# Attention output projections as three products of rounded parts

## The edit

The branch weights become five split units of 1 MB, two of them for `sw`. The outputs are split as well: ScalarE writes their rounded part, VectorE the rest (`outputs_rest`), and VectorE, not ScalarE, now releases the bank. The roundings and subtractions of the units get places in the lists of ScalarE and VectorE, and TensorE takes the first piece of branch 2 behind the sixth softmax and its last piece behind the last transposes. The output units move one slot on.

```diff
+BRANCH_UNITS = (0, 1, 2, 2, 3)
+DENSE += [("br", i, HALF) for i in range(len(BRANCH_UNITS))]
 DENSE += [("out", i, HALF) for i in range(4)]
...
+LAST_DENSE = [max(n for n in range(N_DENSE) if n % 4 == s) for s in range(4)]
...
-                        sp.wait_ge(*DENSE_DONE[L, N_DENSE - 4 + s])
+                        sp.wait_ge(*DENSE_DONE[L, LAST_DENSE[s]])
...
-                    if 1 <= i <= 12:
+                    if i:
                         rounds(L, 15 + i)
...
-                    dst = OTS[BRANCH[kind]][:, :, b * P:b * P + P]
+                    dst = OTS_HI[BRANCH[kind]][:, :, b * P:b * P + P]
+                    filled(se, at(L, J_OX[n]))
                     src = PS[J_OX[n][0]][:, 0:tiles * P].rearrange("p (a n) -> p a n", a=tiles)
...
+                    act(dst, src, ACT.Copy, scale=SUBG if kind == "df" else 0.5).then_inc(outputs_rounded, 1)
...
                     if n == 5:
-                        rounds(L, DENSE_AT["out", 0])
+                        rounds(L, DENSE_AT["br", 3])
...
+                rounds(L, DENSE_AT["br", 4], DENSE_AT["out", 0])
+                half_outputs(5)
                 rounds(L, DENSE_AT["out", 1])
-                half_outputs(5)
                 for i in range(4):
                     se.wait_ge(merged2_ready, L * 4 + i + 1)
...
                     if n == 5:
+                        subtracts(L, DENSE_AT["br", 3])
                         gated(1)
...
-                        if n == 5:
-                            subtracts(L, DENSE_AT["out", 0])
                         ve.wait_ge(df_rstd_ready, L * 2 + b + 1)
...
+                def outputs_rest(n):
+
+                    kind, b = SOFT[n] if n >= 0 else ("sb", None)
+                    job = J_OX[n] if n >= 0 else J_SBX[0]
+                    own = slice(0, T) if n < 0 else slice(b * P, b * P + P)
+                    hi, lo = [v[BRANCH[kind]][:, :, own] for v in (OTS_HI, OTS_LO)]
+                    tiles = BRANCH_TILES[BRANCH[kind]]
+                    width = tiles * (T if n < 0 else P)
+                    ve.wait_ge(outputs_rounded, L * 7 + n + 2)
+                    stt(lo, PS[job[0]][:, 0:width].rearrange("p (a n) -> p a n", a=tiles), SUBG if kind == "df" else 0.5, hi,
+                        ALU.mult, ALU.subtract).then_inc(*free(job))
...
                 for n in range(6):
-                    if n < 4:
-                        subtracts(L, 20 + 2 * n)
+                    subtracts(L, 20 + 2 * n)
+                    if n == 4:
+                        subtracts(L, 29)
+                    outputs_rest(n - 1)
                     outputs(n)
...
-                gated(2)
+                subtracts(L, DENSE_AT["br", 4])
+                gated(2, range(3))
+                outputs_rest(5)
+                gated(2, [3])
+                subtracts(L, DENSE_AT["out", 0])
...
-                    w = raw_unit("br", j, kn)
+                    own = [split_unit("br", u, 2, D) for u, of in enumerate(BRANCH_UNITS) if of == j]
                     for i in some:
                         ps = take(J_BR[j][i])
                         for a in range(2):
-                            last = project(J_BR[j][i], ps[:, a * T:(a + 1) * T], w, (2 * i + a) * P,
-                                           lambda k: OTS[j][:, k, :], kn=kn)
+                            cut = slice((2 * i + a) * P, (2 * i + a + 1) * P)
+                            for k in range(kn):
+                                w_hi, w_lo = own[k // 2]
+                                last = three(ps[:, a * T:(a + 1) * T], OTS_HI[j][:, k, :], OTS_LO[j][:, k, :],
+                                             w_hi[:, k % 2, cut], w_lo[:, k % 2, cut], k == 0, k == kn - 1)
...
                         branch(1, range(4))
-                        branch(2, (0,))
                     outputs(n)
-                branch(2, (1, 2, 3))
+                branch(2, range(3))
                 turn_outputs(5)
+                branch(2, (3,))
                 branch(3, range(4))
```

More of the change, by code:

```diff
@@ L54 @@
 DENSE += [("gate", i, HALF) for i in range(16)]
-DENSE += [("br", i, n * D) for i, n in enumerate(BRANCH_TILES)]
+BRANCH_UNITS = (0, 1, 2, 2, 3)
+DENSE += [("br", i, HALF) for i in range(len(BRANCH_UNITS))]
 DENSE += [("out", i, HALF) for i in range(4)]
@@ L58 @@
 DENSE_AT = {(what, i): n for n, (what, i, _) in enumerate(DENSE)}
-N_SPLIT = N_DENSE - len(BRANCH_TILES)
+LAST_DENSE = [max(n for n in range(N_DENSE) if n % 4 == s) for s in range(4)]
 DENSE_WIDTH = sum(w for _, _, w in DENSE)
@@ L471, in build_program @@
         merged2_rounded = sem("merged2_rounded")
+        outputs_rounded = sem("outputs_rounded")
         branch_gated = sem("branch_gated")
@@ L816, in split_number @@
         def split_number(L, n):
-            return L * N_SPLIT + (n if n < DENSE_AT["br", 0] else n - len(BRANCH_TILES))
+            return L * N_DENSE + n
         MOE_SLOTS = [s for s in range(4)]
@@ L841, in build_program @@
                 elif what == "br":
-                    job = J_BR[i][3]
+                    job = J_BR[BRANCH_UNITS[i]][3]
                 else:
@@ L924, in build_program @@
         ROT = region(6144, 4, P)
-        OTS = [region(8192, 2, T), region(8704, 2, T), region(9216, 4, T), region(10240, 2, T)]
+        ots_hi = HID_LO[:, :, :].rearrange("p f n -> p (f n)")[:, 8192:10752].rearrange("p (k n) -> p k n", n=T)
+        OTS_HI = [ots_hi[:, 0:2, :], ots_hi[:, 2:4, :], ots_hi[:, 4:8, :], ots_hi[:, 8:10, :]]
+        above = W_HI[:, :, :].rearrange("p a n -> p (a n)")
+        sb_keys_too = HT_HI[:, :, :].rearrange("p k n -> p (k n)")[:, 14592 - 11264:15104 - 11264]
+        OTS_LO = [v.rearrange("p (k n) -> p k n", n=T) for v in
+                  (above[:, 0:512], sb_keys_too, above[:, 16128 - 15360:17152 - 15360], above[:, 18176 - 15360:18688 - 15360])]
         MQT = region(10752, MLA_HEADS, T)
@@ L1570, in half_outputs @@
                     tiles = OUT_HEADS[kind] // 2
-                    dst = OTS[BRANCH[kind]][:, :, b * P:b * P + P]
+                    dst = OTS_HI[BRANCH[kind]][:, :, b * P:b * P + P]
+                    filled(se, at(L, J_OX[n]))
                     src = PS[J_OX[n][0]][:, 0:tiles * P].rearrange("p (a n) -> p a n", a=tiles)
[L1573 to L1578, removed]
+                    act(dst, src, ACT.Copy, scale=SUBG if kind == "df" else 0.5).then_inc(outputs_rounded, 1)
+                filled(se, at(L, J_SBX[0]))
+                act(OTS_HI[1], cat(J_SBX[0], 2, T), ACT.Copy, scale=0.5).then_inc(outputs_rounded, 1)
                 exps(0)
@@ L3250, in taken @@
                     emptied(pe, at(L, job))
-                def raw_unit(what, i, k):
-                    u = dense_unit(L, what, i)
-                    return loaded(pe, u)[:, 0:k * D].rearrange("p (k n) -> p k n", k=k)
                 def split_unit(what, i, k, width):
@@ L3862, in dense_weights @@
             if what == "br":
-                row = tiles(a["w_br_" + "abcd"[i] + "_2"][l])
+                first = sum(j == BRANCH_UNITS[i] for j in BRANCH_UNITS[:i]) * 2 * P
+                row = tiles(a["w_br_" + "abcd"[BRANCH_UNITS[i]] + "_2"][l][first:first + 2 * P])
             elif what in ("c", "v"):
```

## The computation

```python
gates = jax.nn.sigmoid(jnp.einsum('bsd,de->bse', x, w_gate) + b_gate).reshape(b, s_len, N_BRANCH, D_MODEL)
merged = (gates[:, :, 0] * jnp.einsum('bsw,wd->bsd', o_a, w_br_a)
          + gates[:, :, 1] * jnp.einsum('bsw,wd->bsd', o_b, w_br_b)
          + gates[:, :, 2] * jnp.einsum('bsw,wd->bsd', o_c, w_br_c)
          + gates[:, :, 3] * jnp.einsum('bsw,wd->bsd', o_d, w_br_d))
return jnp.einsum('bsd,de->bse', merged, w_out)
```

## Where the time went without the edit

| | before |
|---|---|
| median of 3 runs | 2188.58 us (2188.11 to 2190.32) |
| profiled execution, its own time | 2188.21 us |
| its span in the profile | 2186.4 us |
| TensorE (PE) busy | 2089.4 us, 96% |
| VectorE (DVE) busy | 1158.0 us, 53% |
| ScalarE (ACT) busy | 767.1 us, 35% |
| mean granted TensorE clock | 0.993 |

### Profiler output for the unedited kernel

How to read it: one execution, slowest core, us unless ns; L and a number is a source line. 1 busy time by engine, 2 the same in 40 slices (tenths; PEclk the granted TensorE clock), 3 DMA queues, 4 the chain that set the end, 5 groups by cost and what they waited for, 6 DMA issues and landing times.

```text
span 2186.4 us, 28588 instructions
## 1 busy us (share of the span) xinstructions
PE 2089.4 (96%) x11804; PEld 1626.4 (74%) x11804; DVE 1158.0 (53%) x1729; ACT 767.1 (35%) x1183; POOL 64.3 (3%) x98
## 2 busy tenths in 40 slices
PE   5999999999999999999999999999899999999996
PEld 3677787888897789979998854556599988645563
DVE  3333324377684355565646642457666466533475
ACT  3111122255452244443544222334335432222251
POOL 0000000010010000000000200000000002000000
PEclk9999999999999999999999999999999999999998
DMA  9655522122243255535333268989554332599894
GB/s 364 241 219 218 218 94 106 58 73 82 97 155 116 97 192 184 181 106 179 135 116 136 71 264 356 395 337 397 202 181 152 116 130 77 216 364 376 347 397 183
DMA packets 55328, 433.60 MB, mean 198 GB/s; under 512 B 7328, under 2 KB 8608, under 8 KB 17696
## 3 DMA queue, kind: packets, MB, share of 16 engines
q1 hardware_dynamic: 51344, 423.35, 50.4%
q10 hardware_dynamic: 3856, 8.42, 1.1%
HBM read 430.71 MB, written 1.05 MB: 197 GB/s over the span
## 4 chain that ended last, share of the span: by engine, by line
PE 55%; issue 34%; DVE 5%; DMA 3%; ACT 1%; DVEq 1%; POOL 0%; POOLq 0%; SPq 0%; ACTq 0%
PE bank L2909 33%; PE bank L3676 5%; PE bank L2902 3%; PE bank L3672 3%; PE bank L3725 2%; DMA ring<-in_l_moe_in 2%; PE bank L2830 2%; PE bank L3736 1%; PE bank L3065 1%; PE bank L3723 1%; DMA ring<-in_early 1%; PE bank L3690 1%; PE bank L3588 1%; DVE X L2738 1%; PE bank L2843 0%
## 5 line engine op out<-in xcount | busy, mean ns | idle before, releaser
L2909 PE MATMUL bank<-HT_LO,ring_lo 128*128 128x256 f32 (+1 forms) x992 | 286.3, 289 | 0.0
L2909 PE MATMUL bank<-X_HI,ring_lo 128*128 128x256 f32 x1472 | 267.7, 282 | 3.7 <-issue 3.7
L2909 PE MATMUL bank<-HT_HI,W_HI 128*128 128x512 f32 (+1 forms) x704 | 238.8, 339 | 9.2 <-DVE ring_lo L1915 5.3
L2909 PE MATMUL bank<-HT_HI,ring_lo 128*128 128x512 f32 (+1 forms) x704 | 240.0, 341 | 0.0
L2909 PE MATMUL bank<-HT_LO,W_HI 128*128 128x512 f32 (+1 forms) x704 | 237.9, 338 | 0.0
L2909 PEld LDWEIGHTS bank<-X_HI,ring_lo 128*128 128x128 f32 x1472 | 228.0, 188 | 5.5 <-issue 5.4
L1199 ACT ACTIVATE W_HI<-ring 128x2048 fp32r<-128x2048 f32 x66 | 126.4, 1915 | 280.7 <-PE bank L2909 227.5
L2909 PEld LDWEIGHTS bank<-HT_LO,ring_lo 128*128 128x128 f32 x992 | 186.5, 188 | 3.2 <-issue 0.5
L1915 DVE TENSOR_TENSOR ring_lo<-ring,W_HI 128x2048 fp32r<-128x2048 f32 x66 | 151.0, 2287 | 59.7 <-ACT W_HI L1199 59.6
L2282 DVE TENSOR_TENSOR ring_lo<-ring,ring_lo 128x2048 fp32r<-128x2048 f32 (+2 forms) x64 | 143.1, 2247 | 40.4 <-ACT ring_lo L1452 39.2
L2909 PEld LDWEIGHTS bank<-HT_HI,W_HI 128*128 128x128 f32 x704 | 132.9, 189 | 31.3 <-issue 10.3
(11 more groups left out here) (545 smaller groups left out, 3725.0 us busy)
## 6 DMA issues: line engine op xcount, KB each, us to landing
ring<-in_early SPq DMA_DIRECT2D x54, 2048.0 KB, 8.0
ring<-in_l_moe_in SPq DMA_DIRECT2D x36, 2048.0 KB, 14.3
ring<-in_l_dense SPq DMA_DIRECT2D x62, 1024.0 KB, 4.8
ring<-in_l_moe_out SPq DMA_DIRECT2D x14, 2048.0 KB, 14.8
ring<-in_early SPq DMA_DIRECT2D x23, 1024.0 KB, 4.8
slot<-in_l_moe_in SPq DMA_DIRECT2D x10, 2048.0 KB, 10.8
slot_xg<-in_l_moe_in SPq DMA_DIRECT2D x10, 2048.0 KB, 12.0
HT<-in_l_moe_in SPq DMA_DIRECT2D x8, 2048.0 KB, 9.4
```

The source lines that it names most:

```text
L2909: last = mm(out, a, b, start=start and n == 0, stop=stop and n == 2)
```

## Measured

Slower: a run takes 1.2% more time than it did.

| | before | after |
|---|---|---|
| median | 2188.35 us (4 runs, 2185.73 to 2190.32) | 2213.61 us (4 runs, 2212.36 to 2214.53) |
| ratio to before | | 1.0122, 95% interval 1.0109 to 1.0134 |
| span of the profiled execution | 2186.4 us | 2212.1 us |
| TensorE / VectorE / ScalarE busy | 2089.4 / 1158.0 / 767.1 us | 2096.4 / 1188.4 / 784.3 us |
| mean granted TensorE clock | 0.993 | 0.978 |

The kernel became slower by 25 us. "Stretch" is the time from TensorE's first transposes of the fifth softmax to its first transposes behind the output projection. Both stretches together grew by 22.6 us of the 25.7 us by which the span grew (155.05 - 132.48).

A forecast was written before the change was run, and what follows sets the result against it. TensorE was taken to set the pace, but the softmax chain through VectorE to end the stretch. Waits and later delays against 3.6 us saved were estimated at 5.5 us lost per layer, 11 in all: 2199.5 us, 8 in 10 for 2188 to 2207.

The forecast's parts named there:

- Three products save 7.2 us of TensorE time in each layer: First layer's stretch: 80 raw products of 0.444 us become three rounded products every 0.35 us, so 7.2 us leave each layer.
- Two subtractions and the low outputs lie ahead of the bank's release and cost 4.0 us of wait at the fifth softmax: Ahead of VectorE's copy: two subtractions of 2.28 us and 0.69 us of low outputs, 1.28 us idle: 4.0 us lost.
- The sixth softmax comes some 4 us later on VectorE: Scores, exponentials and mixing of the sixth softmax follow in order on VectorE, so they come some 4 us later.
- TensorE gets to the sixth softmax sooner, with less to do, and waits; the saving of the first branches is swallowed: Sixth softmax: TensorE, one group of products fewer, waits; 2.9 us saved on 32 products of two branches is swallowed.
- Three later subtractions (6.8 us) among the gate products hold up the end: Behind the sixth softmax, VectorE has three more subtractions (6.8 us) and another low half among the gate products.
- The second output unit, loaded later, holds up the rounding of the merged features: The second output unit waits for the third branch, holding up the merged features' rounding; no size of its own.
- 5.5 us lost in each layer, 11 us in all: Net estimate for the whole kernel: 5.5 us lost in each of two layers, 11 us in all, giving 2199.5 us.
- The sum itself: Per layer: 4.0 us wait and unsized later delays, against 3.6 us saved in the last 40 products, estimated 5.5 us lost.
- the saving at 3.6 us: The last 40 products on TensorE: 3.6 us saved, set against the losses.

## Looking back

### Why the prediction was right in direction and too small in size

The main cause of the 25 us: VectorE's new work stands in the serial chain from one softmax to the next, TensorE runs dry behind it, and behind each long wait TensorE's clock is granted at half for some microseconds. "The two stretches" below are the parts of the two layers from the transposes of the fifth softmax to the end of the output projection; they hold 22.6 of the 25.7 us by which the profiled execution grew. With the two subtractions of the first two branches moved out of that chain the kernel took 2200.3 us instead of 2213.6. With all of VectorE's work left in place and the waits filled with dummy products, the granted clock in the first layer's stretch was 1.00 and the kernel took 2203.7 us, 9.9 us less, of which 6.7 us lie in the two stretches. The two effects overlap, since the move also removes one of the clock's falls; they are not to be added.

- *Three products save 7.2 us of TensorE time in each layer.* As to the rate, right: at the full clock the three products of a step take 0.34 us after the change, against 0.444 us for the raw one. At the half clock they take 0.64 us, more than the raw product, and a part of them ran so: those from 1214.76 to about 1219 us among them.
- *Two subtractions and the low outputs lie ahead of the bank's release and cost 4.0 us of wait at the fifth softmax.* Right: TensorE waited 4.09 us, and the weighing of the fifth softmax began 3.7 us later behind its transposes than before (5.2 us for 1.5).
- *The sixth softmax comes some 4 us later on VectorE.* Too little: VectorE's mixing ended 25.7 us behind the fifth softmax's transposes, where before it was 20.3, so 5.4 us later. The weighing between the two took 3.67 us in place of 1.97, and these 1.7 us stand in the same chain.
- *TensorE gets to the sixth softmax sooner, with less to do, and waits; the saving of the first branches is swallowed.* Right as to the wait and the saving: it waited 3.32 us where before it did not wait. It did not get there sooner (22.5 us behind the fifth softmax's transposes, 22.2 before): the longer wait, the slow weighing and products at half the clock had taken up what was saved. With the first piece of branch 2 put back ahead of this softmax (its units split earlier, the first two subtractions early too) the wait was gone and the kernel took 2193.5 us, 6.8 us less than with the early subtractions alone.
- *Three later subtractions (6.8 us) among the gate products hold up the end.* Mis-sized: with all five subtractions cut to a column each the kernel took 2198.5 us, 1.8 us less than with the first two of them moved, a difference within the noise of these runs. With TensorE running dry and slow ahead of them, the later three were nearly free. One of them does not stand among the gate products: it delays the release of the bank at the sixth softmax, where TensorE waited 1.49 us ahead of the weighing, against 0.40 before.
- *The second output unit, loaded later, holds up the rounding of the merged features.* The trace has it: ScalarE waited 7.2 us for a load there and TensorE 2.6 us for the low parts of the merged features. No run changed that alone, so its price stays open.
- *5.5 us lost in each layer, 11 us in all.* This is the step that failed. The sum took every duration at the full clock and had no term for the clock. The stretches grew by 11.5 and 11.1 us. In the first layer, 16 products of the weighing took 3.67 and 3.68 us in place of 1.97 at a granted clock of 0.50, the output projection took 23.63 us in place of 22.34, and the projections from 1214.76 to 1218.95 us ran at 0.64 us a step; at 0.34 they would have taken about 2 us less. By this estimate the clock cost some 6.7 us there, about what the forecast lacked (11.5 - 5.5 = 6.0).
- *The sum itself.* It prices the wait at 4.0 us and the saving at 3.6 us; the other 5.1 us of the 5.5 stand for the later subtractions, the group of products moved behind the sixth softmax and the late output unit together, without a size for each. The subtractions among them were nearly free. That the forecast came to half of the loss is therefore in part luck; the direction rests on the wait for VectorE, which came as described.

On the clock of the first layer after the change, the Trainium skill's page "TensorE: Matmul & The Clock Gate", section "What's actually happening", says that "the default state is throttled, and activity releases the throttle". The trace agrees: 0.50 behind the wait of 4.09 us, then 1.00 from 1195.2 to 1208 us, up to the next long wait. The same page, section "Wait — 56ns, not 53.3ns?", has matmuls at half clock start N ÷ 1.2 GHz apart, which gives an estimate of 213 ns for 256 columns; the trace agrees with three in 0.64 us (213 ns each) behind the wait at the sixth softmax.

What stays open: 3.1 us of the span's growth lie outside the two stretches. Between the two stretches 544.0 us pass after the change and 539.7 us before; in the first layer's experts TensorE waited 2.6 us for split pieces that ScalarE rounded 1.3 us later than before (1.64 us of idle for the load, against 0.33). Another 1.5 us passed at the second softmax of the second layer, where the granted clock was 0.50 from 1724.2 to 1727.5 us after the change, although TensorE waited at most 0.70 us there in either kernel. Not every execution shows this growth: the changed kernel with the overlong dummies does the same work between the stretches, and only 538.9 us passed there. Its cause stays open. Nor is it settled which of the remaining waits for VectorE makes the last 0.2% of the kernel that took 2193.5 us; its loss lies in the two stretches (68.60 and 68.92 us, before 66.24 in both).

### What to carry to other kernels

Work that is cheap by the mean (VectorE was 53% busy) is dear where it stands ahead of the instruction that releases the pacing engine; look at the idle time ahead of that one instruction, and put new work into a wait that is already there. A faster stage that is fed by a chain on other engines meets that chain: move filler work with it, not away from it. And a wait on TensorE can cost more than its length, as those of 4.09 and 3.32 us did here: price the microseconds behind it at half the clock too, or fill it, with dummies no longer than the wait. Dummies of 7.03 and 9.60 us in these waits made the kernel slower (2217.9 us).

### What the runs showed of the hardware that was not expected

TensorE's clock fell behind waits far shorter than a stage: to 0.50 behind 4.09 us and behind 3.32 us, and to 0.50 from 1236.42 to 1239.40 us behind one of 2.56 us. A long wait is not the only occasion: at the second softmax of the second layer it was 0.50 from 1724.2 to 1727.5 us, with no wait over 0.70 us. Busy shares hide it, for a slow engine counts as busy: TensorE's busy time rose from 2089.4 to 2096.4 us, although three rounded products take 0.34 us at the full clock where the raw one took 0.444.

A subtraction that took 2.28 us elsewhere took 3.43 us while an add of GpSimd ran; the timeline of the kernel after:

```profile
1229.11 1.29 POOL L1761 TENSOR_TENSOR arena<-arena,X 128x512 f32<-128x512 f32 x1 [0.90 <-DVEq L2531]
...
1229.12 3.43 DVE L2289 TENSOR_TENSOR ring_lo<-ring,ring_lo 128x2048 fp32r<-128x2048 f32 x1
```

The excess of 1.15 us is close to the 1.29 us of the add. In the traces of all eight kernels every subtraction of this size that ran beside such an add took 2.82 to 3.43 us, and no other took more than 2.30 us; the kernel before has two of 2.86 us. That the two engines held each other up is still only argued from this; no run separated them.
